# A gated projection as seven half-sized products, with two smaller changes to the expert stage

**Profiler page.** The page is one execution under the profiler, slowest core; times in us unless marked ns, Lnnn a source line. Parts: engine busy times, 40 slices in busy tenths (PEclk is TensorE's granted clock), DMA queues, the critical chain, the costliest instruction groups (busy, mean ns, idle before and its releaser), DMA issues. The chain is left out here.

```text
span 3549.1 us, 75172 instructions
## 1 busy us (share of the span) xinstructions
PE 3341.4 (94%) x31504; PEld 2861.6 (81%) x31504; DVE 1936.4 (55%) x3300; ACT 1369.2 (39%) x1943; POOL 560.1 (16%) x792
## 2 busy tenths in 40 slices
PE   7999999999799998989999989939999999999997
PEld 5778888787677777878888878739999999999997
DVE  4666666666545656652122136676565656565553
ACT  5445454444255654330000013424444444444442
POOL 3555545555000000000000000000000100010000
PEclk9999999999899999999999999959999999999999
DMA  4221222211234334421211235436666666666662
GB/s 143 56 82 53 71 70 63 77 50 44 77 113 152 124 114 145 136 78 30 59 30 30 65 120 166 148 112 218 206 204 209 198 212 198 209 200 211 203 213 72
DMA packets 361219, 439.96 MB, mean 124 GB/s; under 512 B 15236, under 2 KB 300196, under 8 KB 360100
## 3 DMA queue, kind: packets, MB, share of 16 engines
q1 hardware_dynamic: 351784, 403.20, 35.3%
q0 software_dynamic: 9216, 33.56, 4.1%
HBM read 369.59 MB, written 67.13 MB: 123 GB/s over the span
## 5 line engine op out<-in xcount | busy, mean ns | idle before, releaser
L2635 PE MATMUL bank<-ex_x_hi,ex_w_lo 128*128 128x256 f32 x2048 | 581.5, 284 | 2.0 <-DVE ex_x_lo L2816 2.0
L2636 PE MATMUL bank<-ex_x_lo,ex_w_hi 128*128 128x256 f32 x2048 | 580.2, 283 | 0.0
L2637 PE MATMUL bank<-ex_x_hi,ex_w_hi 128*128 128x256 f32 x2048 | 580.0, 283 | 0.0
L2631 DVE TENSOR_TENSOR ex_w_lo<-ex_w_loaded,ex_w_hi 128x2048 fp32r<-128x2048 f32 x192 | 434.0, 2289 | 240.0 <-ACT ex_w_hi L2627 235.6
L2627 ACT ACTIVATE ex_w_hi<-ex_w_loaded 128x2048 fp32r<-128x2048 f32 x192 | 359.7, 1905 | 198.9 <-PE bank L2637 183.9
L2635 PEld LDWEIGHTS bank<-ex_x_hi,ex_w_lo 128*128 128x128 f32 x2048 | 393.6, 192 | 2.8 <-issue 2.2
L2636 PEld LDWEIGHTS bank<-ex_x_lo,ex_w_hi 128*128 128x128 f32 x2048 | 393.7, 192 | 0.6
L2637 PEld LDWEIGHTS bank<-ex_x_hi,ex_w_hi 128*128 128x128 f32 x2048 | 393.7, 192 | 0.0
L2689 POOL CAST ex_idx<-moe_idx_all 128x2 uint32 (+1 forms) x16 | 3.0, 186 | 1782.0 <-POOLq L79 1470.7
L264 PE MATMUL bank<-columns_columns_hi,weights_weights_lo 128*128 128x512 f32 x544 | 227.1, 417 | 9.4 <-DVE columns_columns_lo L848 4.4
L266 PE MATMUL bank<-columns_columns_hi,weights_weights_hi 128*128 128x512 f32 x544 | 214.4, 394 | 0.0
(11 more groups left out here) (463 smaller groups left out, 8229.3 us busy)
## 6 DMA issues: line engine op xcount, KB each, us to landing
ex_w_loaded<-in_wg SPq DMA_DIRECT2D x64, 1024.0 KB, 5.4
ex_w_loaded<-in_wu SPq DMA_DIRECT2D x64, 1024.0 KB, 6.5
ex_w_loaded<-in_wd SPq DMA_DIRECT2D x64, 1024.0 KB, 5.2
plain_weights<-in_w_in SPq DMA_DIRECT2D x70, 512.0 KB, 4.7
gl_ada_tile<-in_ada_w SPq DMA_DIRECT2D x48, 512.0 KB, 4.4
plain_columns<-hT_dram SPq DMA_DIRECT2D x14, 1024.0 KB, 7.4
sc_w_loaded<-in_sc_w_in SPq DMA_DIRECT2D x23, 512.0 KB, 6.5
plain_columns<-in_x SPq DMA_DIRECT2D x16, 512.0 KB, 6.3
```

Of the source, the lines that this page charges most:

```text
L2631: nc.vector.tensor_tensor(w_lo[c % SPLIT][:], raw[:, c % LOADED, :], w_hi[c % SPLIT][:].bitcast(F32), ALU.subtract).then_inc(s["lo"], 1)
L2635: nc.tensor.matmul(psum, ll, rh, start=first, stop=False)
L2636: nc.tensor.matmul(psum, lh, rl, start=False, stop=False)
L2637: return nc.tensor.matmul(psum, lh, rh, start=False, stop=last)
```

**Timings so far.**

| what | us |
|---|---|
| median of three runs | 3556.56 |
| the profiled execution, its own time | 3550.91 |
| its span | 3549.1 |
| TensorE busy | 3341.4 |
| VectorE busy | 1936.4 |
| ScalarE busy | 1369.2 |
| GpSimd busy | 560.1 |

**Reference program.**

```python
# T = 2048 tokens, D = 1024, 16 experts, 256 tokens each, all float32
def short_conv_mixer(h, w_in, conv_w, w_out):
    gate_b, gate_c, v = jnp.split(h @ w_in, 3, axis=-1)      # w_in is 1024 x 3072
    return (gate_b * dwconv_centred(gate_c * v, conv_w)) @ w_out   # three taps

def expert_choice_ffn(h, w_router, w_gate, w_up, w_down):
    aff = jax.nn.softmax(h @ w_router, axis=-1)
    g, idx = lax.top_k(jnp.swapaxes(aff, 1, 2), 256)
    xs = h[idx]
    hid = silu(xs @ w_gate) * (xs @ w_up)
    ...
```

**Change tried.** The hidden tokens are worked in two groups of 1024 and the output columns in four pairs of 128-column blocks, three weights each: 24 units. In a unit a 2 x 2 block matrix of weights (512 features by 128 columns each) meets a 2 x 2 block matrix of tokens (512 features by 512 tokens each). Its product is built from seven block products and sums of blocks in place of eight block products. Four sums of weights are made for each unit and four sums of tokens for each group, and all seven pieces of either are split in high and low parts. The weights are loaded for each group, so twice. One raw weight buffer of 1 MB serves all units. The results are put together by VectorE from four PSUM banks and an SBUF tile. The token differences of the first group are begun in the output product before. The early gate_c product and the early load of the next output weights are gone, and the loops are written out.

In the choice, ScalarE counts the third candidate by adding signs, and three small matmuls add up the counts. In the experts, the first half of the transposes waits for one hidden product fewer.

```diff
@@ output product before the stage, VectorE, at tiles 14 and 15
+                def differences(n):
+                    of = lambda kbs, first_token: hidden[:, kbs, first_token + n * 256:first_token + n * 256 + 256]
+                    b11, b12, b22 = of(slice(0, 4), 0), of(slice(0, 4), QT), of(slice(4, 8), QT)
+                    t1, t2 = [ahead.diff[:, m, :, n * 256:n * 256 + 256] for m in range(2)]
+                    dve.wait_ge(s["kept"], 16)
+                    nc.vector.tensor_tensor(t1, b12, b11, ALU.subtract).then_inc(s["differences"], 1)
+                    dve.wait_ge(s["differences"], 3 * n + 1)
+                    nc.vector.tensor_tensor(b12, b22, b12, ALU.subtract).then_inc(s["differences"], 1)
+                    nc.vector.tensor_tensor(t2, b22, t1, ALU.subtract).then_inc(s["differences"], 1)
@@ short_conv, loads
-                    for i in range(3):
-                        wait_for(sp, s["lo"], cb * 3 + i)
-                        sp.dma_start(raw[i][:], wv[:, :, bass.ds(cb * P + (AT[i] + P), P)]).then_inc(loads[i], 16)
+                for n in range(1, UNITS + 1):
+                    if n < UNITS:
+                        _, c, i = parts(n)
+                        sp.wait_ge(s["w_lo"], 7 * n)
+                        sp.dma_start(raw[:], wv[:, :, AT[i] + c * 2 * P:AT[i] + (c + 1) * 2 * P]).then_inc(s["raw"], 16)
+                    if n % 3 == 0:
+                        store(n - 1)
@@ short_conv, TensorE
+                for n in range(UNITS):
+                    g, c, i = parts(n)
+                    for at in range(7):
+                        psum = x(n, BANK_OF[at])[:]
+                        more = at >= 4
+                        pe.wait_ge(s["t_lo"], 7 * g + at + 1)
+                        pe.wait_ge(s["w_lo"], 7 * n + LO_ORDER.index(at) + 1)
...
+                        if at == 4:
+                            pe.wait_ge(s["p1"], n + 1)
+                        if at >= 5:
+                            pe.wait_ge(s["c22"], 2 * n + at - 4)
+                        hi, lo = t_hi[:, at], tokens_lo(g, at)
+                        for kb in range(H):
+                            nc.tensor.matmul(psum, w_lo[:, at, kb, :], hi[:, kb, :], start=(kb == 0 and not more), stop=False, skip_group_check=more)
+                            nc.tensor.matmul(psum, w_hi[:, at, kb, :], lo[:, kb, :], start=False, stop=False, skip_group_check=more)
+                            mm = nc.tensor.matmul(psum, w_hi[:, at, kb, :], hi[:, kb, :], start=False, stop=(kb == H - 1), skip_group_check=more)
+                        mm.then_inc(s["u"], 1)
@@ short_conv, VectorE
+                def middle(n):
+                    dve.wait_ge(s["u"], 7 * n + 4)
+                    dve.wait_ge(s["p1"], n + 1)
+                    go(nc.vector.tensor_tensor(um[:], um[:], x(n, 1)[:], ALU.add))
+                    dst = target(n, 1, 1)
+                    first = parts(n)[2] == 0
+                    part = dst if first else tmp[:]
+                    go(nc.vector.tensor_tensor(part, um[:], x(n, 2)[:], ALU.add), s["c22"])
+                    go(nc.vector.tensor_tensor(part, part, x(n, 3)[:], ALU.add), s["c22"])
+                    if not first:
+                        save_u(n, 1)
+                        go(nc.vector.tensor_tensor(dst, dst, tmp[:], ALU.mult))
...
+                for n in range(UNITS):
+                    switch, more = n == UNITS // 2 - 1, n + 1 < UNITS
+                    if n:
+                        weights_sum(n, S4)
+                        weights_lo(n, S2)
+                        if n == UNITS // 2:
+                            turned_lo(1, T2)
+                        rest(n - 1, 0, 3, s["ended"])
+                        weights_lo(n, S4)
+                        if n == UNITS // 2:
+                            for piece in (B21, T4, B22):
+                                turned_lo(1, piece)
+                    if n % 3 == 2:
+                        convolve(n)
+                    if switch:
+                        turned_sum(1, T1)
+                        turned_sum(1, T3)
+                        turned_lo(1, B11)
+                    if more:
+                        weights_lo(n + 1, A11)
+                        weights_sum(n + 1, S1)
+                        weights_sum(n + 1, S3)
+                        weights_lo(n + 1, S3)
+                    middle(n)
+                    if more:
+                        weights_sum(n + 1, S2)
+                        weights_lo(n + 1, S1)
...
+                    corner(n)
+                    if more:
+                        weights_lo(n + 1, A12)
+                    rest(n, 1, 2)
+                    if more:
+                        weights_lo(n + 1, A22)
@@ choose, ScalarE, VectorE and TensorE
+                for r in range(HIGH + LOW):
+                    act.wait_ge(s["candidates"], r + 1)
+                        nc.scalar.activation(sign[:], moved[:], ACT.Sign, bias=cand[:, 2:3], scale=-1.0, accum_out=signs[:, 2:3]).then_inc(s["counted_act"], 1)
...
-                        for j in range(3):
+                        for j in range(2):
                             ins = nc.vector.tensor_scalar(junk[:, j * 256:j * 256 + 256], values, cand[:, j:j + 1], 0.0, over, ALU.add, accum_out=cnt[:, j:j + 1])
...
+                    nc.tensor.matmul(at, same_r[:], base[:], start=True, stop=False)
+                    pe.wait_ge(s["counted_act"], r + 1)
+                    nc.tensor.matmul(at, less_r[:], signs[:], start=False, stop=False)
                     pe.wait_ge(s["counted"], r + 1)
-                    nc.tensor.matmul(bank[1][:, 0:4], same_r[:], cnt[:], start=True, stop=True).then_inc(s["summed"], 1)
+                    nc.tensor.matmul(at, same_r[:], cnt[:], start=False, stop=True).then_inc(s["summed"], 1)
@@ experts, TensorE
-        def turn_tokens(pe):
+        def turn_tokens(pe, kept=None):
             for h in range(2):
+                if kept is not None:
+                    pe.wait_ge(s["hid"], kept + h)
...
-                        pe.wait_ge(s["hid"], e * KD + KD)
                         for h in range(2):
                             pe.wait_ge(gathered[h], e * 16 + 32)
-                        turn_tokens(pe)
+                        turn_tokens(pe, e * KD + KD - 1)
```

More of the change, by code:

```diff
@@ L1890, in __init__, with out_product @@
         F32R = mybir.dt.float32r
-        shapes = [("hT", [P, KD, T]), ("first_w", [P, KD, P])]
+        shapes = [("hT", [P, KD, T]), ("differences", [P, 2, KD // 2, 512])]
         with Phase("plain") as plain:
[L1893 to L1912, removed]
+            self.plain, self.diff = [sb(nc, plain, n, shape) for n, shape in shapes]
+        self.lo, self.diff_lo = [sb(nc, ctx, f"{n}_split", shape, F32R) for n, shape in shapes]
+        self.w_raw = sb(nc, ctx, "first_w", [P, KD, 2 * P])
+        self.w_next = w_in.rearrange("(kb p) n -> p kb n", p=P)[:, :, D:D + 2 * P]
+def out_product(nc, k, mT, w, resid, gate_row, norm_row, scale_row, shift_row, store, turn_dst, g_col, cols_dram, final, ahead=None, cols_buf=None):
     first = final is not None
@@ L1938, in out_product @@
         row_a = sb(nc, ctx, "row_a", [P, D])
+        if not first:
+            next_w = [sb(nc, ctx, f"w_loaded{i}", [P, 4, 512])[:] for i in range(2)]
         raw = None if first else [next_w[0], next_w[1], h[:].rearrange("p a (b n) -> p (a b) n", n=512), next_w[0]]
@@ L1977, in _ @@
                 else:
-                    sp.dma_start(mt[0][:], mv[:, :, at(0)]).then_inc(m_in[0], 16)
+                    for c in range(2):
+                        sp.dma_start(raw[c], wv[quarter(c)]).then_inc(loaded[c], 16)
+                        if c == 0:
+                            sp.dma_start(mt[0][:], mv[:, :, at(0)]).then_inc(m_in[0], 16)
                     for c in range(2, 4):
@@ L2014, in _ @@
                 each_step(sp, step)
+                if first:
+                    sp.wait_ge(s["next_w"], 16)
                 for i in range(2):
@@ L2116, in step @@
                         root_mean(t, odd, 0, s["sq"], s["var"], s["sd"])
[L2117 to L2122, removed]
                         if first:
@@ L2214, in step @@
                             nc.vector.tensor_scalar(h[:, odd, :], x[:, odd, :], stat[:, odd, 7:8], None, ALU.mult).then_inc(s["h"], 1)
[L2215 to L2220, removed]
+                            if isinstance(t, int) and TT - 2 <= t < TT:
+                                differences(t - TT + 2)
                         else:
@@ L2228, in out_product, with short_conv @@
         meet(nc, s)
-def short_conv(nc, k, ahead, w_in, conv_col, zT, w_out, next_w):
+def short_conv(nc, k, ahead, w_in, conv_col, zT):
     wv = w_in.rearrange("(kb p) n -> p kb n", p=P)
     F32R = mybir.dt.float32r
-    with Phase("sc") as ctx:
[L2238 to L2242, removed]
+    H, HALF = KD // 2, T // 2
+    PAIRS, GROUPS = KD // 2, 2
+    UNITS = GROUPS * PAIRS * 3
```

(130 more changed lines are left out.)

213 lines of the change are left out of this document (121 added, 92 removed).

**Forecast.** TensorE sets the projection's time, but VectorE and one load were to take most of the ideal gain. The sum 19 + 14 - 15, about 18 us more, shaded a little for earlier loads, gave 3570 us, range 3522 to 3602.

**Outcome.** About level: a run takes 0.44% more time than it did.

The kernel takes 3568.83 us (median of six runs, 3565.01 to 3572.97) against 3553.19 us for the kernel before in six runs. The ratio is 1.0044, with a 95% interval of 1.0032 to 1.0056: the change makes the kernel about 0.44% slower. The profiled executions differ by somewhat more, 3571.2 us against 3549.1 us of span: that of the changed kernel, 3572.97 us, is the slowest of its six.

The account below looks back on a forecast made before the run.

Parts of the forecast that it names:

- Matmuls are 0.225 us each, and 60 us is the ideal gain: In the projection, TensorE-bound: 2016 matmuls in place of 2280, 0.225 us each, units at least 18.9 us, ideal gain about 60 us.
- The load inside the loop makes a unit about 21.4 us: In each projection unit, the 5.4 us raw weight load and VectorE's following operations delay the sixth product: about 21.4 us.
- VectorE and not only the load: In the projection, most of the ideal gain of about 60 us was expected to go into VectorE and one load.
- The first unit about 42 us, the two units at the change of token group (the switch) about 60: In the projection, seven token splits and a weight wait make the first unit 42 us; sums and splits make two units 60.
- The stage 550 us in place of 531: Whole projection stage: 21 ordinary units at 448 us, plus the first unit and the token group change, 550 against 531 us.
- The token differences cost 3.7 us ahead of the stage: In the product before the projection, the token differences add 3.7 us to its tail.
- About 10 us for the missing early load and the larger last store: The lost early weight load and a 1 MB last store add about 10 us.
- The choice 5 us faster: In the choice, one of three counting passes of 0.475 us goes in 15 rounds: about 5 us saved after new setup.
- The experts 10 us faster: In the experts, most of the 11.8 us that transposes waited for the hidden product goes, say 10 us.
- The strongest way to the other side: In the projection, load and VectorE stay hidden, units take 19.1 us: about 3520 us; faster overall was given 0.31.

**Why the prediction was right, and where its terms were off.**

The prediction was 3570 us with a range of 3522 to 3602, slower as the likeliest side. The kernel took 3568.83 us, 0.44% more than the 3553.19 us before. The main cause of this outcome: the product in seven parts does take 264 matmuls out of the stage, but every unit's weights come into one raw buffer, and that load lies between the last low part of one unit and the first of the next, inside the loop of units. TensorE waits behind it, and runs at a lower mean clock. With that load split in two and released earlier, and the store put behind it, the kernel took 3524.62 us, 44.2 us less, with the same arithmetic on every engine. Set against the old projection with the same two small changes (3533.30 us), the new projection as it stands cost 35.5 us, and the small changes gave about 20 back. The load is not all that ate the ideal gain: the sums and splits at the change of token group cost another 19.3 us.

- **Matmuls are 0.225 us each, and 60 us is the ideal gain.** Right in count and pitch: 2016 against 2280, and 0.227 us from one to the next where no wait falls (with the 24 that were done ahead of the stage it is 288, or 65 us). TensorE's busy time in the stage fell by 32 us only, as part of the matmuls ran at the lower clock, and its idle time rose by 59 us, from 9.8 to 68.9.
- **The load inside the loop makes a unit about 21.4 us, a triple (three units, one for each weight) 64.2.** Right in mechanism and in sum: the triples between 1667.95 and 1797.95 us took 65.3 and 64.7 us. The working as written gives less than it says: 15 us and two products of 2.7 us are 20.4 us, and the missing 1 us, for the sums that release the sixth product, is not named. It was wrong in how the wait is spread. I gave every unit nearly the same wait. Measured in the first group of tokens, the first unit of a triple waits 3.7 to 4.1 us, the second not at all, the third 1.4 to 1.6; in the second group, behind its first triple, it is 2.9 to 3.2 and 1.7 us. What I had missed is that the load for the second unit is issued 0.7 us behind the 1 MB store of the finished triple, and its data are used 7.3 to 8.1 us later instead of 5.2. With the order of the two turned round and nothing else, that became 6.6 to 6.8 us, since the store then follows at once and still slows it, and the kernel took 3554.76 us, 14 us less.
- **VectorE and not only the load.** I named both. The load is the larger share by far: two of three convolution taps left out, 39 us of VectorE work, brought back 7 us, while two half loads released earlier brought back 26 us with no work removed.
- **The first unit about 42 us, the two units at the change of token group (the switch) about 60.** From the first work of the stage to the end of the first unit it is 40 us. With the sums and splits at the change of token group left out the kernel took 3549.51 us, 19.3 us less; I had 17 (60 less 43). Both held.
- **The stage 550 us in place of 531.** Measured 557.6. The excess of about 8 us lies in three places: the triple behind the first unit took 66.3 us and the one behind the switch 68.8 where 64.2 were expected, and the triple with the switch 84.3 where 81.4 were (60 and one unit of 21.4); that is 9.6 us, of which the first unit and the last triples gave 2 back. After those long waits the clock was lower for a while, 0.81 in the windows from 1600 and from 1880 us; the sum had no term for the clock. The 68.8 us are not a backlog of the switch: with its sums and splits left out that triple still took 67.4 us. In the full change the load of its third unit, with no store ahead, was used 6.8 us after its issue; why it was slow stays open.
- **The token differences cost 3.7 us ahead of the stage.** Undersized: 9.4 us. Two batches of three subtractions, about 3.6 us each, were inserted in front of VectorE's other work. I took the first to be hidden; the last tile's scaling came 5.4 us later, and the second batch delayed the last two tiles again.
- **About 10 us for the missing early load and the larger last store.** Oversized: 6.1 us.
- **The choice 5 us faster.** Measured 4.9. A round went from 2.25 to 1.84 us, 6.1 us in 15 rounds, less the longer setup.
- **The experts 10 us faster.** Undersized: 15.1 us. I counted the 11.8 us of idle time in front of the matmuls of the transposes. The weight load unit had 14.4 us of idle time in front of the same instructions, about 1 us for each of 15 experts, and 15.1 us came back; that these belong together is read from their size, no run takes them apart. With the old projection kept and the two small changes alone, the kernel took 3533.30 us, 19.8 us less than before, so this gain does not hang on the projection.
- **The strongest way to the other side: load and VectorE stay hidden, about 3520 us.** It did not happen in the change. It was near what the stage can do, though: with the half loads and the store moved the kernel took 3524.62 us.

The errors happen to cancel: 8 us more in the stage and 6 us more ahead of it, against 4 us less behind it and 5 us more gained in the experts, leave about 4. The sum had said 18 us more, and the traces differ by 22; the medians differ by only 15.6. The forecast of 3570 us was 13.4 more than the 3556.56 us known then, after something was taken off for earlier loads, and the kernel before came out at 3553.19 us beside the change. That the median came within 1.2 us of the forecast is therefore in good part luck.

**What to carry to other kernels.**

A form with fewer products pays in TensorE's time and costs in operand sums, and in how early each operand is needed. Before it is judged, follow the raw operand's buffer round its loop: last read, release, load, first use, and see what stands behind the first use in the program order of the engine that uses it. Release a buffer by halves as they are read, and put a store that nobody waits for behind the load that the next step waits for, well behind if that can be had: 0.4 us behind it, the store still slowed the load. Here these two edits turned 0.44% slower into 0.78% faster. Most of that 0.78% belongs to the two small changes, which give 0.54% with the old projection: the mended new projection is only 7 to 9 us faster than the old one, of an ideal 60.

**What the runs showed of the hardware.**

The cost of a wait on TensorE is more than the wait. The mean granted clock of the stage was 0.99 before, 0.93 in the full change and 0.96 with the loads moved, and a third of the 46.2 us that moving them saved (16.3 us) was busy time. Which waits bring the lower level I could not tell from their length alone: behind 4.14 us the first matmul took 0.77 us and the 20 us around it had a clock of 0.83. Behind 3.72 us the first took 0.47 us, but the 20 us from there on had a clock of 0.91. Behind 2.68 us, at 1925.92 us, the first took 0.77 us again, those behind it started 0.43 us apart, and the window's clock was 0.83.

The two levels, 1.2 and 2.4 GHz, can be read from the starts of matmuls of 512 columns. Behind a wait of 17.4 us, in the output product, they start 0.43 us apart (the timeline of the full change, weight loads and other engines left out):

```profile
2142.45 0.63 PE L2023 MATMUL bank<-oq_w_lo,oq_m_hi 128*128 128x512 f32 x1
...
2142.88 0.63 PE L2024 MATMUL bank<-oq_w_hi,oq_m_hi 128*128 128x512 f32 x1
...
2143.31 0.63 PE L2022 MATMUL bank<-oq_w_hi,oq_m_lo 128*128 128x512 f32 x1
```

In the steady part of the projection they start 0.227 us apart. The Trainium skill, "TensorE: Matmul & The Clock Gate", the section that begins "Wait — 56ns, not 53.3ns?", gives 426.7 and 215.7 ns for these; at the lower level the trace agrees, at the higher one it is 5% above, and the measurement decides.

Two transfers of 1 MB issued less than 1 us apart are slower than one alone. In the window from 1784 to 1794 us, with the load 0.7 us behind the store, the load took 7.6 us and the store 6.2 (below), against 5.1 for a load alone. With the store 0.4 us behind the load, in the run with their order turned round, the load took 6.7 us and the store 9.0.

```profile
hidden_first_w<-in_sc_w_in SPq DMA_DIRECT2D x1, 1024.0 KB, 7.6
z_dram<-sc_conv SPq DMA_DIRECT2D x1, 1023.0 KB, 6.2
```

Whether a second raw buffer would do the same as the two half loads was not tried, nor whether it helps to put the two sums that TensorE waits for ahead of the four operations on the new weights in VectorE's program.
